# Output projection of a decoder layer taken by input blocks on row-centred weight tiles, with the mean of the second norm taken from its residual alone

## The chip, the cores and the metric

The kernel runs on all 8 NeuronCores of one Trainium2 chip. Each core computes its own block of 128 prompt rows and one sample group of 4 rows; no core waits for another. The metric is the device time of the slowest core in microseconds (us), as the median over runs. The engines are TensorE (PE; PEld is its weight load), VectorE (DVE), ScalarE (ACT), GpSimd (POOL) and SyncE (SP), which here issues the weight transfers.

## The reference, cut to what matters

```python
D_MODEL = 1024;  D_FF = 2816;  ALPHA = 2 ** 0.25

def layer_norm(x, g, b):
    mu  = mean(x, axis=-1)
    var = mean((x - mu)**2, axis=-1)
    return (x - mu) * rsqrt(var + 1e-5) * g + b

x   = LN1(ALPHA * x + 0.5 * SwiGLU_1(x))
y_a = stick_breaking_attention(q, k, v) @ w_proj_a
y_b = conv_module(conv_in)                      # ends in w_proj_b
mix = (sigmoid(g_a) * y_a + sigmoid(g_b) * y_b) @ w_out
x   = LN2(ALPHA * x + mix)
x   = LN3(ALPHA * x + 0.5 * SwiGLU_2(x))
```

The norms run over the 1024 features of a row. All inputs and outputs are fp32.

## The kernel before, in words

**Layout.** Activations lie with the features on the 128 partitions: a tile such as `x1o[128, 8, 132]` holds 8 blocks (`kb`) of 128 features, and 132 columns, the core's 128 prompt rows and 4 sample rows (`NQ`). A mean over features is therefore a sum over partitions and blocks; it is made by TensorE with the tile `avg`, whose entries are all 1/1024, and the result stands on every partition.

**Stages.** The program goes through six functions on each engine in turn: `ffa` and `ffb` (first feed-forward for two groups of rows), `gap` and `far` (first norm, keys, values and attention), `mix` (the two projections `w_proj_a`, `w_out` and the second norm), `ff2` (second feed-forward and third norm). Waits on counting semaphores are written out by hand; each engine does its instructions in the order of the code.

**Weights.** SP brings one tile of 128x1024 fp32 (512 KB) after the other in the order of `stream()`. In the last part of the stream (from the seventh tile of `w_proj_b` on: 2 of those, 8 `pa`, 8 `out`, then for each j of the 22 hidden blocks two `f2` and one `d2`) the tiles go round 11 places (`tail_places`, `place_free`): a tile is issued (L445) once the tile 11 earlier has been used, which `w_used` counts. The transfers of SP go out in order.

**Start.** While the first data is on its way TensorE runs 5 products on a tile of zeros, 240 columns each (L622; an fp32 product stands as two MATMUL records). Then the first two weight tiles are taken together by blocks as the blocks of `xa` are split (L630), and from L524 on come whole tiles.

**Mix.** `whole_linear` (L550) makes one output block of 128 features: 8 fp32 products, one for each input block, in one PSUM bank. After the 8 blocks of `w_proj_a` (`pa`) DVE makes `mixr[:, m]` from each (L1946 multiplies by a gate, L1948 adds the other branch). Then follow the 8 blocks of `w_out` (`out`), of which the first two are taken up to their last input block first. DVE adds each output block to ALPHA times the residual `x1o` as it is finished (L1952), and then comes the second norm: 8 products with `avg` (L570), subtraction of the mean in two halves on DVE (L584), squares on ACT (L597), 8 products with `avg` for the variance (L577), logarithm and exponential on ACT (L601, L603), 8 scalings on DVE (L591), 8 shifts on ACT to `x2` (L608). `keep_warm` (L1905) puts 3 and 4 products of 240 columns into the waiting times of TensorE.

**ff2.** For each j, TensorE makes two blocks (`f2`, gate and up) with `whole_linear` and then 8 products of `hidden_h[:, j]` with the 8 column blocks of tile `d2 j` (L1978), which add up over all j in PSUM banks 4 to 6. The third norm needs no mean of this sum: DVE has taken from each row of the `d2` tile its mean over the 1024 outputs (`centre_tile`: sum L2024, division L2026, subtraction L2028), and the residual is centred by a mean product (L1991) of a sum over the blocks that POOL has made (L1897). At the end DVE adds residual and sums in three parts (L2054), ACT squares each (L2007), TensorE takes the variance (L1995), and ACT logarithm and exponential.

**Residual.** The output of the first norm lies in DRAM (`x1_scratch`) during attention; ACT brings it back to `x1o` with one transfer (L1812) once the last attention scores are out, and `x1_moved` counts it.

## Time and profile before

| | |
|---|---|
| median of 3 runs | 1308.43 us (1308.41 to 1393.58) |
| the profiled execution: time | 1308.31 us |
| its span (slowest core, core 6) | 1306.5 us |
| spans of the 8 cores | 1303.3 to 1306.5 us |
| PE busy | 1287.8 us, 99% |
| DVE, ACT, POOL busy | 666.5, 486.6, 333.2 us |
| chain that ended last | PE 94%, DVE 3%, issue 1%, ACT 1% |

The span is the time from the first to the last instruction of one core; the time of an execution lies 1.8 us above it here. A row of the timeline gives the start in us, the time taken (of all merged instructions, from the first start to the last end), engine, line, operation, the tiles out<-in, the shape, the count, and in brackets the idle time before it and what ended it. The end of a matmul is modelled: a fresh one starts some 0.16 us before the one before it is said to end.

### The profile page before, as it was taken

What the parts mean: (1) busy time and instruction counts of PE and PEld (TensorE: products, weight loads), DVE (VectorE), ACT (ScalarE), POOL (GpSimd) and SP (SyncE); (2) the same over time, 40 slices, a digit from 0 to 9 for tenths busy, and PEclk for the clock granted to TensorE, in tenths of its full rate; (3) what the DMA queues carried; (4) which work ended last, traced back from release to release, by engine and by line L of the source; (5) the groups of instructions that cost most, each with busy time, mean ns of one, the idle gap of its engine ahead of it and who ended that gap; (6) DMA issues with size and microseconds to landing.
All of it is one profiled execution on the core that took longest, in us unless ns stands there. A gap on an engine that the chain in (4) does not pass through costs nothing.

```text
span 1306.5 us, 21873 instructions; the slowest of 8 cores (1303.3 to 1306.5 us)
## 1 busy us (share of the span) xinstructions
PE 1287.8 (99%) x9103; PEld 1250.9 (96%) x9103; DVE 666.5 (51%) x1134; ACT 486.6 (37%) x711; POOL 333.2 (26%) x176
## 2 busy tenths in 40 slices
PE   8999999999999999999999999999999999999997
PEld 8999999999999999999999998998998999999997
DVE  4224222223676785767851431468666877325443
ACT  5333442323553352533522322256435555301001
POOL 2655655457102001020034625213140000001000
PEclk8999999999999999999999999999999999999999
DMA  6653344342344342543474424112121212497992
GB/s 196 191 162 122 117 131 129 113 129 65 110 150 131 114 149 80 176 132 114 149 177 145 120 65 145 65 65 65 49 101 63 81 33 66 159 294 233 291 291 88
DMA packets 52345, 171.75 MB, mean 131 GB/s; under 512 B 7956, under 2 KB 10644, under 8 KB 52248
## 3 DMA queue, kind: packets, MB, share of 16 engines
q1 hardware_dynamic: 46448, 158.29, 38.1%
q0 software_dynamic: 2304, 8.39, 2.0%
q10 hardware_dynamic: 3496, 3.69, 1.4%
q8 instruction: 72, 1.18, 0.4%
q14 instruction: 25, 0.20, 0.1%
HBM read 167.92 MB, written 2.42 MB: 130 GB/s over the span
## 4 chain that ended last, share of the span: by engine, by line
PE 94%; DVE 3%; issue 1%; ACT 1%; DMA 0%; DVEq 0%; ACTq 0%
PE ps L524 39%; PE ps L846 11%; PE ps L550 9%; PE ps L651 7%; PE ps L537 4%; PE ps L1711 4%; PE ps L992 3%; PE ps L1702 3%; PE ps L1978 3%; PE ps L539 2%; PE ps L1506 1%; PE ps L630 1%; PE ps L1773 1%; PE ps L1757 1%; PE ps L1228 1%
## 5 line engine op out<-in xcount | busy, mean ns | idle before, releaser
L462 POOL TENSOR_TENSOR wl<-raw,wh 128x1024 fp32r<-128x1024 f32 x117 | 282.6, 2429 | 587.2 <-ACT wh L457 587.0
L457 ACT CAST wh<-raw 128x1024 fp32r<-128x1024 f32 x202 | 208.5, 1046 | 338.4 <-PE ps L524 121.3
L524 PE MATMUL ps<-xb,wh 128*128 128x320 f32 x1408 | 265.9, 311 | 0.0
L524 PEld LDWEIGHTS ps<-xb,wh 128*128 128x128 f32 x1408 | 220.3, 188 | 4.6 <-issue 4.0
L524 PE MATMUL ps<-xa,wh 128*128 128x388 f32 x800 | 207.0, 340 | 0.0
L524 PE MATMUL ps<-xb,wl 128*128 128x320 f32 x704 | 160.5, 309 | 0.0
L524 PEld LDWEIGHTS ps<-xa,wh 128*128 128x128 f32 x800 | 145.3, 188 | 0.0
L524 PE MATMUL ps<-xa,wl 128*128 128x388 f32 x400 | 135.3, 338 | 0.0
L462 DVE TENSOR_TENSOR wl<-raw,wh 128x1024 fp32r<-128x1024 f32 x85 | 103.2, 1223 | 39.6 <-ACT wh L457 39.2
L524 PEld LDWEIGHTS ps<-xb,wl 128*128 128x128 f32 x704 | 117.7, 188 | 0.0
L923 DVE TENSOR_TENSOR acc_b<-acc_b,ps 128x640 f32<-128x640 f32 x80 | 65.6, 821 | 98.1 <-PE ps L846 98.1
L846 PE MATMUL ps<-ghb,wh 128*128 128x320 f32 x320 | 99.5, 311 | 0.5 <-DVE acc_b L923 0.5
L846 PE MATMUL ps<-ghb,wl 128*128 128x320 f32 x320 | 98.9, 309 | 0.0
L846 PE MATMUL ps<-glb,wh 128*128 128x320 f32 x320 | 98.9, 309 | 0.0
L718 DVE SCALAR_TENSOR_TENSOR tma<-tma,ps 128x388 f32<-128x388 f32 x22 | 12.3, 559 | 146.5 <-PE ps L524 141.6
L1077 DVE SCALAR_TENSOR_TENSOR taps<-glu,wdw,taps 128x162 f32<-128x162 f32 x224 | 83.6, 449 | 0.0
L537 PE MATMUL ps<-xa,wh 128*128 128x264 f32 (+1 forms) x320 | 79.3, 338 | 0.0
L524 PEld LDWEIGHTS ps<-xa,wl 128*128 128x128 f32 x400 | 75.1, 188 | 0.0
L539 PE MATMUL ps<-xa,wl 128*128 128x132 f32 (+1 forms) x320 | 73.5, 230 | 0.0
L904 DVE SCALAR_TENSOR_TENSOR tmb<-tmb,ps 128x640 f32<-128x640 f32 x22 | 18.1, 821 | 92.5 <-PE ps L524 92.4
L699 DVE TENSOR_TENSOR acc_a<-acc_a,ps 128x388 f32<-128x388 f32 x88 | 48.2, 557 | 31.4 <-PE ps L651 31.4
L846 PEld LDWEIGHTS ps<-ghb,wh 128*128 128x128 f32 x320 | 60.1, 188 | 2.0 <-issue 1.0
(263 smaller groups left out, 2327.3 us busy)
## 6 DMA issues: line engine op xcount, KB each, us to landing
raw<-in_w_tiles SPq DMA_DIRECT2D x226, 512.0 KB, 4.3
w_ring<-in_w_tiles SPq DMA_DIRECT2D x66, 512.0 KB, 5.5
acc_b<-in_xb_t SPq DMA_DIRECT2D x8, 320.0 KB, 4.3
raw<-in_w_tiles SPq DMA_DIRECT2D x4, 256.0 KB, 7.6
acc_a<-in_xa_t ACTq DMA_DIRECT2D x4, 194.0 KB, 7.7
acc_a<-in_xa_t SPq DMA_DIRECT2D x4, 194.0 KB, 9.9
x_scratch<-cy ACTq DMA_DIRECT2D x1, 528.0 KB, 2.7
out_k_t<-ka ACTq DMA_DIRECT2D x1, 528.0 KB
```

The costliest lines, as they stand in the source:

```text
L457: act.copy(high(n), place(PLACE_OF[n])).then_inc(S["w_high"], 1)
L462: eng.tensor_tensor(low(n), place(PLACE_OF[n]), high(n).bitcast(F32), ALU.subtract) \
L524: mm = pe.matmul(out, w(n, kb * P, (kb + 1) * P), x[:, part, kb, cols], start=(kb == 0 and k == 0), stop=(kb == KB - 1 and k == 2))
L537: pe.matmul(out.rearrange("p (h n) -> p h n", h=2), high(n, kb * P, (kb + 1) * P), both, start=(kb == 0), stop=False, skip_group_check=True)
L539: mm = pe.matmul(out[:, 0:width], low(n, kb * P, (kb + 1) * P), both[:, 0, :], start=False, stop=(kb == KB - 1), skip_group_check=True)
L550: mm = pe.matmul(ps[:, bank, 0:NQ], whole(n, kb * P, (kb + 1) * P), x[:, kb, :], start=(kb == 0), stop=(kb == KB - 1), skip_group_check=True)
L651: mm = pe.matmul(ps[:, 4 + d % 4, 0:TA], w(n + k, d * P, (d + 1) * P), x[:, 2 * (g % 2) + k, :], start=(k == 0 and i == 0), stop=(k == 1 a ...
L699: dve.tensor_tensor(acc_a[:, d, :], acc_a[:, d, :], ps[:, 4 + d % 4, 0:TA], ALU.add) \
L846: mm = pe.matmul(ps[:, 2 * (d % 2) + c, 0:CH], w(n + k, d * P, (d + 1) * P), x[:, (2 * g + k) % 3, BOTH[c]], start=(k == 0 and i == 0), st ...
L923: dve.tensor_tensor(duo(acc_b[:, d, :]), duo(acc_b[:, d, :]), pset(d % 2), ALU.add) \
L1077: dve.scalar_tensor_tensor(out=dst, in0=src, scalar=wdw[:, i, j:j + 1], in1=dst, op0=ALU.mult, op1=ALU.add).then_inc(S["tap_done"], 1)
L1711: mm = pe.matmul(ps[:, bank, 0:2 * P], xb[:, x, kb, part * P:(part + 1) * P], w(tile, off, off + 2 * P), start=(kb == 0 and k == 0), stop= ...
```

## The change

1. `w_out` is stored as row tiles, `row_tiles` in place of `col_tiles`: tile kb holds the 128 input features of block kb and all 1024 outputs.
2. DVE takes from each row of each `out` tile its mean (`centre_rows`, the former `centre_tile` made general): tile m-1 behind the two instructions that make `mixr[:, m]`, the last behind all.
3. TensorE takes the `out` tiles by input blocks: 8 products for each kb, adding up in banks 4 to 6 over all kb. It waits for `row_cent` and `mix_done`.
4. POOL sums the 8 blocks of the residual `x1o` into `x2[:, 0]` (`mix_pool`), and one mean product of it goes between the `pa` tiles 5 and 6. DVE takes this mean from `x1o` in two halves before the residual is added.
5. Residual and sums are added in three parts, ACT squares three parts, and the variance product goes to bank 1. The 8 mean products (L570), the subtraction behind them (L584) and the 3 products of `keep_warm` between mean and variance are no longer there.
6. In ff2, POOL's sum of `x2` waits for `h_done` 1.
7. The number of products on zeros at the start goes from 5 to 8.

```diff
             pe.wait_ge(S["consts_set"], 1)
-            for _ in range(5):
+            for _ in range(8):
                 pe.matmul(ps[:, 7, 0:240], tma[:, 0, 0:P], tma[:, 0, 0:240], start=True, stop=True)
...
+        def mix_pool(pool):
+            pool.wait_ge(S["x1_moved"], 32)
+            for kb in range(1, KB):
+                if kb > 1:
+                    pool.wait_ge(S["resid_sum"], kb - 1)
+                pool.tensor_tensor(x2[:, 0, :], x1o[:, 0, :] if kb == 1 else x2[:, 0, :], x1o[:, kb, :], ALU.add) \
+                    .then_inc(S["resid_sum"], 1)
+
         def ff2_pool(pool):
+            pool.wait_ge(S["h_done"], 1)
...
+        def centre_rows(dve, what, t):
+
+            n, k = PLACE[what, t], t if what == "out" else KB + t
+            landed(dve, n)
+            total, mean = row_sum[:, k % 2:k % 2 + 1], row_mean[:, k % 2:k % 2 + 1]
+            dve.tensor_reduce(total, whole(n, 0, D), mybir.AxisListType.X, ALU.add).then_inc(S["row_sum"], 1)
+            dve.wait_ge(S["row_sum"], k + 1)
+            dve.tensor_scalar(mean, total, 1.0 / D, None, ALU.mult).then_inc(S["row_mean"], 1)
+            dve.wait_ge(S["row_mean"], k + 1)
+            dve.tensor_scalar(whole(n, 0, D), whole(n, 0, D), mean, None, ALU.subtract).then_inc(S["row_cent"], 1)
...
                 if m >= 4:
                     pe.wait_ge(S["mix_a"], m - 3)
                 whole_linear(pe, W_PA + m, m % 4, cy)
-            pe.wait_ge(S["mix_a"], KB - 2)
-            some, rest = range(KB - 1), range(KB - 1, KB)
-            for m in range(2):
-                whole_linear(pe, W_OUT + m, m, mixr, "mix_done", some)
-            for m in range(2):
-                whole_linear(pe, W_OUT + m, m, mixr, "mix_done", rest)
-            for m in range(2, KB):
-                if m < 4:
-                    pe.wait_ge(S["mix_a"], KB + m - 3)
-                else:
-                    pe.wait_ge(S["res_done"], m - 3)
-                whole_linear(pe, W_OUT + m, m % 4, mixr)
-            ln_pe(pe, 1, x1o, 6, "res_done", range(1, KB + 1))
-            keep_warm(pe, 3, 4)
-            ln_pe_var(pe, 1, 7, lsq)
-            keep_warm(pe, 4, 4)
+                if m == 5:
+                    pe.wait_ge(S["resid_sum"], KB - 1)
+                    pe.matmul(ps[:, 7, 0:NQ], avg[:, :], x2[:, 0, :], start=True, stop=True).then_inc(S["resid_mean"], 1)
+            for kb in range(KB):
+                n = W_OUT + kb
+                pe.wait_ge(S["row_cent"], kb + 1)
+                pe.wait_ge(S["mix_done"], kb + 1)
+                for d in range(KB):
+                    mm = pe.matmul(eight_sums(d), whole(n, d * P, (d + 1) * P), mixr[:, kb, :],
+                                   start=(kb == 0 and d % 3 == 0), stop=(kb == KB - 1), skip_group_check=True)
+                    if kb == KB - 1 and d in (2, 5):
+                        mm.then_inc(S["out_part"], 1)
+                mm.then_inc(S["w_used"], 1)
+            eight_var(pe, 1, 2)
+            pe.wait_ge(S["mix_a"], KB)
+            keep_warm(pe, 4, 0)
...
+        def third_squares(act, L):
+
+            for n, some in enumerate(THIRDS):
+                act.wait_ge(S["res_done" if L == 1 else "y_sum"], n + 1)
+                act.activation(lsq[:, some, :], x1o[:, some, :], ACT.Square).then_inc(S["ln_sq"], 1)
...
                 dve.tensor_tensor(mixr[:, m, :], mixr[:, m, :], sig_b[:, m, :], ALU.add).then_inc(S["mix_done"], 1)
+                if m:
+                    centre_rows(dve, "out", m - 1)
+            centre_rows(dve, "out", KB - 1)
             dve.wait_ge(S["x1_moved"], 32)
-            for m in range(KB):
-                dve.wait_ge(S["w_used"], W_OUT + m + 1)
-                dve.scalar_tensor_tensor(out=x1o[:, m, :], in0=x1o[:, m, :], scalar=ALPHA, in1=ps[:, m % 4, 0:NQ],
+            dve.wait_ge(S["resid_mean"], 1)
+            for half in HALVES:
+                dve.tensor_tensor(x1o[:, half, :], x1o[:, half, :],
+                                  ps[:, 7, 0:NQ].unsqueeze(1).broadcast_to([P, KB // 2, NQ]), ALU.subtract) \
+                    .then_inc(S["resid_cent"], 1)
+            dve.wait_ge(S["resid_cent"], 2)
+            for n, some in enumerate(THIRDS):
+                if n < 2:
+                    dve.wait_ge(S["out_part"], n + 1)
+                else:
+                    dve.wait_ge(S["w_used"], W_OUT + KB)
+                dve.scalar_tensor_tensor(out=x1o[:, some, :], in0=x1o[:, some, :], scalar=ALPHA, in1=third_sums(n),
                                          op0=ALU.mult, op1=ALU.add).then_inc(S["res_done"], 1)
-            ln_dve_centre(dve, 1, x1o, 6)
+            dve.wait_ge(S["ln_sq"], 4)
             for kb in range(KB):
                 ln_dve_scale(dve, 1, x1o, tlog[:, 1, :], kb)
...
-    for name, key in (("pb", "w_proj_b"), ("pa", "w_proj_a"), ("out", "w_out")):
+    for name, key in (("pb", "w_proj_b"), ("pa", "w_proj_a")):
         put(name, col_tiles(x[key][0]))
+    put("out", row_tiles(x["w_out"][0]))
```

`eight_sums(d)` is the former `down_sum(d)`: bank 4 + d // 3, columns (d % 3) * 132 on. `eight_var` is the variance of the third norm, now used for both. The rest renames counters.

## Rows read from the trace of the kernel before

**Rows 1.** Spans and granted clock of the cores: two of the eight.
```profile
core 3: 1305.8 us, clock 0.999
core 6: 1306.5 us, clock 0.997
```
**Rows 2.** Chain of waits that ended last, 1140 to 1185 us: start, us, what.
```profile
1170.45 1.81 PE ps L570 x16
...
1173.72 2.07 PE ps L577 x16
```
**Rows 3.** Timeline of PE over the output projection: its first group, its last.
```profile
1155.89 1.74 PE L550 MATMUL ps<-mixr,w_ring 128*128 128x132 f32 x14
...
1163.09 7.36 PE L550 MATMUL ps<-mixr,w_ring 128*128 128x132 f32 x64
```
**Rows 4.** Timeline of DVE and ACT over the mix stage.
```profile
1145.45 0.29 DVE L1946 TENSOR_TENSOR mixr<-sig_a,ps 128x132 f32<-128x132 f32 x1
1145.77 0.29 DVE L1948 TENSOR_TENSOR mixr<-mixr,sig_b 128x132 f32<-128x132 f32 x1
...
1172.29 1.32 DVE L584 TENSOR_TENSOR x1o<-x1o,ps 128x528 f32<-128x528 f32 x2 [1.51 <-PE ps L570]
...
1176.23 0.31 ACT L603 ACTIVATE tlog<-tlog 128x132 f32<-128x132 f32 x1
```
**Rows 5.** Timeline of the kernel's end: last `d2` products, variance, exponential.
```profile
1293.66 3.76 PE L1978 MATMUL ps<-hidden_h,w_ring 128*128 128x132 f32 x32
...
1297.60 2.07 PE L1995 MATMUL ps<-lsq,avg 128*128 128x132 f32 x16 [0.17 <-ACT lsq L2007]
...
1300.11 0.31 ACT L603 ACTIVATE tlog<-tlog 128x132 f32<-128x132 f32 x1
```
**Rows 6.** Timeline of DVE in ff2: the centring of one `d2` tile.
```profile
1182.25 1.21 DVE L2024 TENSOR_REDUCE row_sum<-w_ring 128x1 f32<-128x1024 f32 x1
1183.50 0.15 DVE L2026 TENSOR_SCALAR row_mean<-row_sum 128x1 f32<-128x1 f32 x1
1183.69 0.75 DVE L2028 TENSOR_SCALAR w_ring<-w_ring,row_mean 128x1024 f32<-128x1024 f32 x1
```
**Rows 7.** Line 445 (weight transfers) in two stretches, and SP's timeline: issues, landing.
```profile
L445 SPq DMA_DIRECT2D w_ring<-in_w_tiles x4: 328/592/1161, 1134.6 to 1136.7; - x4
DMA to landing us min/median/max: 5.4/6.9/7.7
...
L445 SPq DMA_DIRECT2D raw<-in_w_tiles x2: 327/327/327, 1138.4 to 1141.7; - x2
DMA to landing us min/median/max: 6.1/6.6/7.2
...
1144.83 0.33 SPq L445 DMA_DIRECT2D raw<-in_w_tiles  x1
```
**Rows 8.** The residual's return: ACT's issue, KB and landing; POOL's adds in ff2.
```profile
1131.84 0.34 ACTq L1812 DMA_DIRECT2D x1o<-x_scratch  x1
...
x1o<-x_scratch ACTq DMA_DIRECT2D x1, 528.0 KB, 4.5
...
1178.47 3.89 POOL L1897 TENSOR_TENSOR mixr<-mixr,x 128x132 f32<-128x132 f32 x6
```
**Rows 9.** Start of core 6: timeline, and two stretches (PEclk is third from last).
```profile
1.09 3.90 PE L622 MATMUL ps<-tma 128*128 128x240 f32 x10 [1.09 <-POOL eps L2098]
8.81 1.02 PE L630 MATMUL ps<-xa,wh 128*128 128x388 f32 x2 [3.82 <-DVE xa L707]
14.22 0.69 DVE L478 TENSOR_TENSOR wl<-raw,wh 128x512 fp32r<-128x512 f32 x1
20.01 0.51 PE L524 MATMUL ps<-xa,wh 128*128 128x388 f32 x2
...
9.60:12.80 3.20, 3.20 (x11) 3.07 (x11) 1.32 (x4) 1.25 (x3) 0.00 (x0) 0.50 0.94 247
14.60:15.00 0.40, 0.40 (x4) 0.40 (x3) 0.40 (x2) 0.40 (x2) 0.00 (x0) 0.97 0.22 92
```

More of the change, by code:

```diff
@@ new lines, in mix_pe, with eight_var @@
+            eight_var(pe, 1, 2)
+            pe.wait_ge(S["mix_a"], KB)
+            keep_warm(pe, 4, 0)
+        def eight_var(pe, bank, first):
+            pe.wait_ge(S["resid_cent"], 2)
+            for kb in range(KB):
+                if kb % 3 == 0:
+                    pe.wait_ge(S["ln_sq"], first + kb // 3)
+                mm = pe.matmul(ps[:, bank, 0:NQ], avg[:, :], lsq[:, kb, :], start=(kb == 0), stop=(kb == KB - 1))
+            mm.then_inc(S["ln_var"], 1)
+        def third_squares(act, L):
+            for n, some in enumerate(THIRDS):
+                act.wait_ge(S["res_done" if L == 1 else "y_sum"], n + 1)
+                act.activation(lsq[:, some, :], x1o[:, some, :], ACT.Square).then_inc(S["ln_sq"], 1)
@@ L1974, in down @@
                 n = PLACE["d2", j]
-                pe.wait_ge(S["d2_cent"], j + 1)
+                pe.wait_ge(S["row_cent"], KB + j + 1)
                 pe.wait_ge(S["h_done"], j + 1)
                 for d in range(KB):
-                    mm = pe.matmul(down_sum(d), whole(n, d * P, (d + 1) * P), hidden_h[:, j % 3, :],
+                    mm = pe.matmul(eight_sums(d), whole(n, d * P, (d + 1) * P), hidden_h[:, j % 3, :],
                                    start=(j == 0 and d % 3 == 0), stop=(j == FT - 1), skip_group_check=True)
@@ L1989, in ff2_pe @@
                 if j == 2:
-                    pe.wait_ge(S["x2_sum"], KB - 1)
-                    pe.matmul(ps[:, 7, 0:NQ], avg[:, :], mixr[:, 0, :], start=True, stop=True).then_inc(S["x2_mean"], 1)
-            for kb in range(KB):
-                if kb % 3 == 0:
-                    pe.wait_ge(S["ln_sq"], 4 + kb // 3)
-                mm = pe.matmul(ps[:, 1, 0:NQ], avg[:, :], lsq[:, kb, :], start=(kb == 0), stop=(kb == KB - 1))
-            mm.then_inc(S["ln_var"], 1)
+                    pe.wait_ge(S["resid_sum"], 2 * (KB - 1))
+                    pe.matmul(ps[:, 7, 0:NQ], avg[:, :], mixr[:, 0, :], start=True, stop=True).then_inc(S["resid_mean"], 1)
+            eight_var(pe, 1, 5)
         def ff2_act(act):
@@ L2004, in ff2_act @@
             nc.scalar.preload_act_table_set("natural_log_exp_and_others")
-            for n, some in enumerate(THIRDS):
-                act.wait_ge(S["y_sum"], n + 1)
-                act.activation(lsq[:, some, :], x1o[:, some, :], ACT.Square).then_inc(S["ln_sq"], 1)
+            third_squares(act, 2)
             ln_act_rstd(act, 2, 1, tlog[:, 0, :], tlog[:, 1, :])
@@ L2014, in ff2_act @@
             act.dma_start(O["y_t"][:, HALVES[0], :], x2[:, HALVES[0], :]).then_inc(S["out_saved"], 16)
-        THIRDS = (slice(0, 3), slice(3, 6), slice(6, KB))
         def ff2_dve(dve):
-            def centre_tile(j):
-                n = PLACE["d2", j]
-                landed(dve, n)
-                total, mean = row_sum[:, j % 2:j % 2 + 1], row_mean[:, j % 2:j % 2 + 1]
-                dve.tensor_reduce(total, whole(n, 0, D), mybir.AxisListType.X, ALU.add).then_inc(S["d2_sum"], 1)
-                dve.wait_ge(S["d2_sum"], j + 1)
-                dve.tensor_scalar(mean, total, 1.0 / D, None, ALU.mult).then_inc(S["d2_mean"], 1)
-                dve.wait_ge(S["d2_mean"], j + 1)
-                dve.tensor_scalar(whole(n, 0, D), whole(n, 0, D), mean, None, ALU.subtract).then_inc(S["d2_cent"], 1)
-            centre_tile(0)
+            centre_rows(dve, "d2", 0)
             for j in range(FT):
@@ L2052, in ff2_dve @@
                     dve.wait_ge(S["w_used"], W_END)
-                width = (some.stop - some.start) * NQ
-                dve.scalar_tensor_tensor(out=x1o[:, some, :], in0=x1o[:, some, :], scalar=ALPHA,
-                                         in1=ps[:, 4 + n, 0:width].rearrange("p (d n) -> p d n", n=NQ),
+                dve.scalar_tensor_tensor(out=x1o[:, some, :], in0=x1o[:, some, :], scalar=ALPHA, in1=third_sums(n),
                                          op0=ALU.mult, op1=ALU.add).then_inc(S["y_sum"], 1)
```

31 lines of the change are left out of this document (18 added, 13 removed).

## The prediction

> **What bounds the kernel now.** I read the spans of the cores first: core 6 is the slowest at 1306.5 us, core 3 follows 0.7 us behind [rows 1]. The page shows PE busy for 99% of the span, and 94% of the chain that ended last lies on PE, so only two kinds of edit can shorten the run: one that takes products away or makes them faster, and one that closes a place where PE stands or fills its time with `keep_warm`. The timeline of PE over the output projection shows no gap: its 128 MATMUL records (64 products) run from 1155.89 to 1170.45 [rows 3], 14.4 us between first and last start, or 0.225 us a product. Behind them the chain goes through the 8 mean products and the variance products at 1173.72 [rows 2], and the exponential ends at 1176.54 (1176.23 + 0.31) [rows 4]. From the last product of the projection to the exponential it is thus 1176.54 - 1170.45 = 6.1 us, in which the chain depends on DVE and ACT in turn. This is the stretch that the change attacks; a second one is the start, where TensorE's clock is low.
>
> **The second norm's chain.** The new chain behind the last product is add in three parts, three squares, variance, logarithm, exponential. The kernel already has this chain, operation for operation and shape for shape, at its end. There the last `d2` product ends at 1297.42 (1293.66 + 3.76), the variance products begin 0.17 us after the first square lets them, at 1297.60, and last 2.07, and the exponential ends at 1300.42 [rows 5]: 3.0 us. The variance products there run without a break, so neither the second nor the third square holds them up, and the last two products of the sum are no bound either. Saved: 6.1 - 3.0 = 3.1 us. What stands behind the exponential (8 scalings, 8 shifts, the first up tile) is unchanged, and the 4 `keep_warm` products stand behind the variance as before, so the same stretch follows 3.1 us earlier.
>
> **The extra mean product.** One product with `avg` now stands between `pa` tiles 5 and 6, where PE has no gap: +0.225 us. It waits for POOL's seven adds. The residual's transfer is issued at 1131.84 and such a one lands 4.5 us later, at 1136.3; six adds take 3.89 us [rows 8], with one more (0.6) they end near 1141. PE comes to this product at about 1155.7 - 2 x 1.8 = 1152. The wait costs nothing, with 11 us to spare. POOL has no other work left in its program there. In ff2 POOL now starts at `h_done` 1, behind the first two up blocks, and has its sum some 3.6 + 0.6 + 4.5 = 8.7 us into the stage (blocks at 1.8 us); PE asks for it behind 8 up blocks and 3 `d2` tiles, 19.8 us into it. Nothing.
>
> **The projection itself.** Still 64 products of 132 columns with 64 weight loads; the `d2` products have the same form and write to the same places, and 32 of their records take 3.76 us [rows 5], the same 0.225 us a product. Nothing. PE starts it at 1155.89 + 0.225 = 1156.1 and wants block kb at 1156.1 + 1.8 kb, the last at 1168.7.
>
> **DVE's centring, the cost that could spoil it.** One centring takes from 1182.25 to 1184.44 (1183.69 + 0.75), 2.2 us [rows 6]; the pair that makes `mixr[:, m]` takes from 1145.45 to 1146.06, 0.6 us [rows 4]. A step of both is 2.8 us, while PE uses 1.8 us a block. So DVE is the slower of the two, and what counts is its head start. It ends the pair of m = 1 at 1146.06 and tile 0 at 1148.3; tile k ends at 1148.3 + 2.8 k, and the last has no pair ahead of it: 1167.3. PE wants tile 0 at 1156.1, 7.8 us later than it is ready, tile 6 at 1166.9 against 1165.1, tile 7 at 1168.7 against 1167.3. The smallest reserve is 1.4 us: no wait. The two halves of the residual's centring (1.32 us by the like instructions [rows 4]) end at 1168.6; the first third of the sums is out after 3 products of the last block, 1169.4. Reserve 0.8 us: nothing. DVE also holds the pairs that free PSUM banks for the `pa` products. The tightest is tile 7, which begins near 1154.1 and needs the gate product of m = 3; that comes behind the centring of tile 1, at about 1151.4. Nothing. Mixing the steps this way, the last `mixr` comes at 1162.9, before tile 7 wants it.
>
> **Landing of the `out` tiles.** DVE now touches tile k at 1146.1 + 2.8 k, PE before at 1155.9 + 1.8 m. Tile 0 is the last of four issues that end at 1136.7, and they land at most 7.7 us later: 1144.4. Tiles 1 and 2 are issued at 1138.4 and 1141.7 and land at most 7.2 us later, 1145.6 and 1148.9; tile 3 at 1144.83 [rows 7], with the largest latency of these rows 1152.5. DVE wants them at 1146.1, 1148.9, 1151.7 and 1154.5. From there each release (a `pa` tile used, every 1.8 us) is quicker than DVE's 2.8. No transfer is late; 1.7 us is the least reserve. SP's order and its number of transfers are the same. A used `out` tile frees its place 0 to 1.6 us earlier or 0.2 us later than now, and the tiles it frees are wanted 20 us later.
>
> **The products on zeros.** Five of them take 3.90 us and PE then stands 3.82 us until the first block at 8.81 [rows 9]. Eight end, at 0.78 us each, by about 7.3 us, inside this gap, so they delay nothing on core 6. What they can bring: core 6 works on its first block at a granted clock of 0.50, the 1.2 GHz level, from 9.60 to 12.80, and is at 2.4 GHz only from 14.6 on [rows 9]. Bounds: nothing at all, as a clock that has fallen in the gap falls again; and, if the clock is high from the first block, what the data allows. The second weight halves are split at 14.91 (14.22 + 0.69); from there 21 products remain, at 0.17 us each (two records of 0.34 overlapping by half give the 0.51 of the row at 20.01 [rows 9]), so whole tiles would begin at 18.5 instead of 20.0: 1.5 us. That is an outer end: core 3, with 0.7 us less to lose [rows 1], has to gain as well. I take 0.4 us, nearer to nothing: a gap of about 1.5 us stays ahead of the block, and the one row there is, behind a gap of 3.8 us, has the clock low.
>
> The Trainium skill (TensorE: Matmul & The Clock Gate, "What's actually happening") says that the low clock is the default, that activity releases it and idleness brings it back, and that the point of the change depends on where the first product falls, so it moves from run to run. By this rule more zeros need not help where a gap is left; the trace agrees so far, with 0.50 on core 6 after its 3.82 us gap.
>
> **Sum.** -3.1 + 0.2 - 0.4 = -3.3 us against the profiled execution's 1308.31: 1305.0. That execution lies 0.1 us below the median of 1308.43, so the forecast for the median is 1305.1.
>
> **Rivals.**
> - *The zeros bring nothing.* The clock falls in what is left of the gap on at least one late core. For: the low clock seen now behind a gap. Against: the gap shrinks from 3.8 to about 1.5 us. -2.9 us: 1305.5. This is the outcome that the page's rule named above would give.
> - *The zeros bring all.* Every late core meets its first block at the high clock; about 1.2 us, between core 6's 1.5 and the 0.7 that separates it from core 3 plus something on that core: 1304.3.
> - *POOL's adds slide under the centring.* If the residual landed some 8 us late, POOL's seven adds would run beside DVE's centring. If each held DVE up for one add, 7 x 0.6 = 4.2 us less 1.4 us of reserve, 2.8 us would come back: 1307.9. Against: 4.5 us of landing, and 1131.84 is early.
> - *DVE's chain becomes the bound and the kernel is slower.* The place is the last `out` tiles: each centring runs beside a DMA stage at full rate and behind `landed`. The reserve of 1.4 us and the gain of 3.3 us are used up at 4.7 us, that is 0.6 us more for each of 8 tiles. If the sum over a row took double (1.2 us more a tile), the chain would be 9.6 us later, PE would wait 8.2, and the time would be 1308.4 + 8.2 - 3.3 = 1313.3. Against it: 22 centrings in ff2 run under the same weight stream at 2.2 us.
> - *The stretch closes only in part*, for instance because the mean products and their `keep_warm` covered something that is late next (the squares, or PE starting slowly without them). Half of 3.1 us would be left: 1306.8. Against: the kernel's end does the same without them.
>
> **How the numbers follow.** Forecast (mix gain whole, 0.2 to 0.8 at the start) 0.42; zeros bring nothing 0.28; zeros bring all 0.13; half closed 0.08; POOL under DVE 0.04; slower 0.03; anything else 0.02. The range takes the first three and the edge of the half-closed case: from 1303.9, where the outer end of the start stands (1308.4 - 2.9 - 1.5 = 1304.0) with little beside it, to 1306.3; it leaves out about 0.16. A change of 2% is 26 us, about what a measurement of this kernel can tell from no change; no case comes near. Within 2%: 0.97; faster 0.01; slower 0.02, for what no case here describes.
>
> **What would show it.** On the page of the changed kernel: from the end of the last `out` product to the end of the exponential 3.0 us (right) or more (wrong); the `out` group on PE without a gap, from about 1156 less the start's gain, to 14.4 us later, with `row_cent` never its releaser; the last subtraction on DVE 1.4 us before PE begins its last block; POOL's seven adds done near 1141; PE's ff2 stage as long as before. At the start, the granted clock of the stretch 9.6 to 12.8 us on core 6 and on core 3 decides between the first two rivals and the forecast. Wrong would be a wait of PE on DVE inside the `out` group, a wait of DVE on a weight transfer, or a start of whole tiles later than 20.0 us.

## The result

The changed kernel takes 1305.63 us (median of 14 runs, 1304.64 to 1471.07) against 1308.49 (14 runs): 2.9 us less. The ratio is 0.9979 with a 95% interval of 0.9972 to 0.9986, so 1.8 to 3.7 us. The profiled execution took 1305.11 us, against 1308.31 before: 3.2 us less. The comparisons leave out runs in which one die is held at a lower clock; that explains the 1471. Nothing here comes near 2%. The measured median lies 0.5 us above the forecast of 1305.1 and inside its range of 1303.9 to 1306.3.

The page after, first its busy times, then its chain:

```profile
PE 1286.7 (99%) x9089; PEld 1249.3 (96%) x9089; DVE 681.4 (52%) x1153; ACT 487.4 (37%) x712; POOL 336.0 (26%) x183
...
PE 94%; DVE 3%; issue 1%; ACT 1%; DMA 0%; DVEq 0%; ACTq 0%
```

The chain that ended last lies on PE for 94%, as before. DVE is busy for 14.9 us more (681.4 against 666.5), mostly the eight centrings, and no product waits for it.

The timeline of PE over the mix stage (core 7, the slowest of this profile), to be laid beside [rows 3] and [rows 2]:

```profile
1144.54 7.81 PE L550 MATMUL ps<-cy,w_ring 128*128 128x132 f32 x68
1152.19 0.39 PE L1952 MATMUL ps<-x,avg 128*128 128x132 f32 x2
1152.42 3.76 PE L550 MATMUL ps<-cy,w_ring 128*128 128x132 f32 x32
1156.02 1.96 PE L1958 MATMUL ps<-mixr,w_ring 128*128 128x132 f32 x16
1157.82 5.56 PE L1958 MATMUL ps<-mixr,raw 128*128 128x132 f32 x48
1163.22 7.36 PE L1958 MATMUL ps<-mixr,w_ring 128*128 128x132 f32 x64
1170.85 2.04 PE L1973 MATMUL ps<-lsq,avg 128*128 128x132 f32 x16 [0.27 <-ACT lsq L1980]
1172.72 1.78 PE L1914 MATMUL ps<-wdw,avg 128*128 128x240 f32 x8
1174.68 7.88 PE L550 MATMUL ps<-x,w_ring 128*128 128x132 f32 x64 [0.18 <-ACT x L608]
1182.40 1.96 PE L2032 MATMUL ps<-hidden_h,raw 128*128 128x132 f32 x16
```

The `out` products (L1958) stand without a gap from 1156.02 to 1170.58. The added mean product (L1952) moves the `pa` products behind it by 0.23 us. And the variance products follow 0.27 us behind the last `out` product, where 3.3 us lay between before.

DVE and ACT around it, and POOL's two sums:

```profile
1163.81 1.21 DVE L1921 TENSOR_REDUCE row_sum<-w_ring 128x1 f32<-128x1024 f32 x1
1165.06 0.15 DVE L1923 TENSOR_SCALAR row_mean<-row_sum 128x1 f32<-128x1 f32 x1
1165.25 0.75 DVE L1925 TENSOR_SCALAR w_ring<-w_ring,row_mean 128x1024 f32<-128x1024 f32 x1
1165.91 1.31 DVE L2001 TENSOR_TENSOR x1o<-x1o,ps 128x528 f32<-128x528 f32 x2
1169.57 1.50 DVE L2010 SCALAR_TENSOR_TENSOR x1o<-x1o,ps 128x396 f32<-128x396 f32 x3 [2.35 <-PE ps L1958]
1173.74 2.22 DVE L591 SCALAR_TENSOR_TENSOR x1o<-x1o,lnp,tlog 128x132 f32<-128x132 f32 x8 [2.67 <-ACT tlog L603]
...
1173.33 0.31 ACT L603 ACTIVATE tlog<-tlog 128x132 f32<-128x132 f32 x1
1174.13 2.48 ACT L608 ACTIVATE x<-x1o,lnp 128x132 f32<-128x132 f32 x8 [0.49 <-DVE x1o L591]
...
1135.19 0.47 POOL L1897 TENSOR_TENSOR x<-x1o 128x132 f32<-128x132 f32 x1 [159.54 <-DMA x1o<-x_scratch]
1135.74 3.17 POOL L1897 TENSOR_TENSOR x<-x,x1o 128x132 f32<-128x132 f32 x6
```

The last tile is centred at 1166.0, while PE begins its last block at 1163.22 + 3 x 1.8 = 1168.6: 2.6 us of reserve (the expectations below say 1168.8 and 2.8, which is 0.2 too much). The exponential ends at 1173.64, 3.06 us behind the last product, against 6.1 us before [rows 3, 4]. The 8 scalings of L591 take 2.22 us, and PE's first four `f2` blocks behind them (gate and up of j = 0 and 1) 7.88; before they took 2.64 and 8.09 (core 6 of that profile):

```profile
1176.58 2.64 DVE L591 SCALAR_TENSOR_TENSOR x1o<-x1o,lnp,tlog 128x132 f32<-128x132 f32 x8 [2.97 <-ACT tlog L603]
1177.52 8.09 PE L550 MATMUL ps<-x,w_ring 128*128 128x132 f32 x64
```

POOL's sum is done at 1138.9, 13 us ahead of the product that wants it.

In all, the slowest cores of the two profiled executions differ by 3.03 us in the norm, less 0.23 for the mean product, by 0.2 us behind the exponential (told below) and by 0.16 us at the start (whole tiles from 19.85 us on in core 7, from 20.01 in core 6 before [rows 9]): 3.16 of the 3.2 us.

### The profile page after: what moved, and what is told of

Its sections match the earlier page's. It is cut to its first block, busy times and chain, and to the rows that moved or that the text cites. A ratio compares the mean times of both kernels' runs of the same rounds, so it can differ in the third digit from the quotient of the medians.

```text
span 1303.3 us, 21876 instructions; the slowest of 8 cores (1300.3 to 1303.3 us)
## 1 busy us (share of the span) xinstructions
PE 1286.7 (99%) x9089; PEld 1249.3 (96%) x9089; DVE 681.4 (52%) x1153; ACT 487.4 (37%) x712; POOL 336.0 (26%) x183
## 4 chain that ended last, share of the span: by engine, by line
PE 94%; DVE 3%; issue 1%; ACT 1%; DMA 0%; DVEq 0%; ACTq 0%
PE ps L524 39%; PE ps L846 11%; PE ps L550 8%; PE ps L651 7%; PE ps L537 4%; PE ps L1711 4%; PE ps L992 3%; PE ps L1702 3%; PE ps L2032 3%; PE ps L539 2%; PE ps L1506 1%; PE ps L1958 1%; PE ps L630 1%; PE ps L1773 1%; PE ps L1757 1%
## 5 line engine op out<-in xcount | busy, mean ns | idle before, releaser
L524 PE MATMUL ps<-xb,wh 128*128 128x320 f32 x1408 | 265.9, 311 | 0.0
L524 PEld LDWEIGHTS ps<-xb,wh 128*128 128x128 f32 x1408 | 220.3, 188 | 4.6 <-issue 4.0
L524 PE MATMUL ps<-xa,wh 128*128 128x388 f32 x800 | 207.0, 340 | 0.0
L524 PE MATMUL ps<-xb,wl 128*128 128x320 f32 x704 | 160.5, 309 | 0.0
L524 PEld LDWEIGHTS ps<-xa,wh 128*128 128x128 f32 x800 | 145.3, 188 | 0.0
L524 PE MATMUL ps<-xa,wl 128*128 128x388 f32 x400 | 135.3, 338 | 0.0
L524 PEld LDWEIGHTS ps<-xb,wl 128*128 128x128 f32 x704 | 117.7, 188 | 0.0
L524 PEld LDWEIGHTS ps<-xa,wl 128*128 128x128 f32 x400 | 75.1, 188 | 0.0
```

The source lines that it names most:

```text
L524: mm = pe.matmul(out, w(n, kb * P, (kb + 1) * P), x[:, part, kb, cols], start=(kb == 0 and k == 0), stop=(kb == KB - 1 and k == 2))
```

## The experiments

Beside the time, three numbers are used that need fewer runs. The first is the span averaged over all 8 cores of all counted runs ("mean core"). By the spread from run to run its standard error is 0.04 to 0.11 us, and 0.2 to 0.3 in the two rows marked "chip held". The kernel before stood at 1305.09, 1305.41 and 1305.09 on three chips, so kernels measured on different chips are compared by their distance from it. The second number is the lag: from the end of the last L478 on DVE (both second weight halves are split) to the first L524 on PE (whole tiles begin), averaged over the cores of one profile. The third is the rest: a core's span less the start of its whole tiles, and of the 8 cores of a profile the least. It leaves out all that happens at the start. All three are worked out from the spans and timelines.

```
kernel                 zeros  median us  kernel before   mean core   that of before   mean lag     rest
before                   5    1308.49        -              -             -              4.28  1286.14
changed                  8    1305.63     1308.49        1302.06          -              3.90  1283.24
changed, 5 zeros         5    1305.80     1308.54        1302.11       1305.09           4.26  1283.24
before, 8 zeros          8    1308.40     1308.54        1304.84       1305.09           3.92  1286.17
changed, mean kept       8    1308.23     1308.54        1304.56       1305.09           4.08  1285.80
variance rounded         8    1303.54     1308.54        1300.25       1305.09           3.87  1281.78
sum twice                8    1313.04     1308.94        1309.09       1305.41           4.10  1289.92
sum half more            8    1308.99     1308.94        1304.85       1305.41           4.40  1285.67
gap filled              11    1306.59     1308.94        1302.36       1305.41           3.89  1283.26
sum early                8    1306.71     1308.94        1302.62       1305.41           4.08  1283.42
changed, again           8    1305.42     1308.60        1301.94       1305.09           3.87  1283.26
no warm, again           8    1306.10     1308.60        1302.21       1305.09           4.04  1283.24
no zeros (chip held)     0    1334.35     1335.56        1326.75       1329.48           4.38        -
no warm (chip held)      8    1330.87     1335.56        1326.03       1329.48           4.01        -
```

**Five zeros with the rest of the change.**

```diff
-            for _ in range(8):
+            for _ in range(5):
```

> The changed kernel with 5 products on zeros in place of 8. Theory A: nearly all of the gain lies in the mix stage, and the zeros only bring each core to the point where the data sets the pace; that is worth about 0.4 us to a mean core, and less to the slowest one, whose data comes late. Then the time is 1305.6 to 1306.1 us. The lag from the second weight half being split (end of the last L478 on DVE) to the first whole tile on TensorE (L524) averages 4.1 to 4.4 us over the cores, against 3.90 in the changed kernel and 4.28 in the one before. Theory B: the zeros carry 0.4 us or more of the gain on the slowest core. Then 1306.2 or above, and the same lag.

Measured: 1305.80 us, ratio to the kernel before 0.9979 (0.9971 to 0.9988), the same ratio as with 8. Mean core 2.98 us below before, lag 4.26. The rest is 1283.24 us with 5 zeros and with 8, 2.90 us below the kernel before. Theory A holds: the gain is that of the stages behind the start.

**Eight zeros with nothing else of the change.**

```diff
-            for _ in range(5):
+            for _ in range(8):
```

> The kernel before with 8 products on zeros in place of 5. Theory A: 1308.0 to 1308.5 us, at most 0.4 below the kernel before; mean lag (last L478 end to first L524) 3.9 us, against 4.28. Theory B: 1307.8 or lower. A lag above 4.1 us would say that the zeros do not hold the clock and that the profile of the changed kernel was luck.

Measured: 1308.40 us, ratio 0.9998 (0.9988 to 1.0007): no change that the time can show, and the interval, from 1.6 us less to 0.9 us more, does not rule out 0.4 us on the slowest core. The mean core gains 0.25 us, about four standard errors of the difference. The lag falls from 4.28 to 3.92 as expected, but 3.92 is a good draw: over the ten profiles with 8 zeros it is 4.03 in the mean, 0.24 us less than the 4.27 of the two with 5.

**The mean step kept.** Products by input blocks and the add in three parts, but with the full mean of the sum. The centring of the `out` tiles, POOL's sum and the extra mean product are left out; the 8 zeros and the later sum of POOL in ff2 stay. The edit, cut to its main places:

```diff
-                pe.wait_ge(S["row_cent"], kb + 1)
+                tile_ready(pe, n)
...
+            for kb in range(KB):
+                if kb % 3 == 0:
+                    pe.wait_ge(S["res_done"], kb // 3 + 1)
+                mm = pe.matmul(ps[:, 7, 0:NQ], avg[:, :], x1o[:, kb, :], start=(kb == 0), stop=(kb == KB - 1))
+            mm.then_inc(S["resid_mean"], 1)
+            keep_warm(pe, 3, 0)
             eight_var(pe, 1, 2)
```

> The changed kernel with the projection by input blocks and the add in three parts, but with no centring of the out tiles and no mean from the residual alone: 8 mean products, 3 warm products and a subtraction (in three parts) stand between the add and the squares again. Theory A (the gain is the mean step itself): from the last product to the end of the exponential 5.5 to 6.2 us, time 1308.0 to 1308.7. Rival (the order by input blocks and the three parts give much of it by themselves): 1306.2 to 1307.5.

Measured: 1308.23 us, ratio 0.9997 (0.9988 to 1.0007). Its PE timeline, and the end of its exponential on ACT:

```profile
1163.49 7.36 PE L1947 MATMUL ps<-mixr,w_ring 128*128 128x132 f32 x64
1170.69 1.96 PE L1955 MATMUL ps<-x1o,avg 128*128 128x132 f32 x16
1172.49 1.38 PE L1906 MATMUL ps<-wdw,avg 128*128 128x240 f32 x6
1173.88 2.07 PE L1967 MATMUL ps<-lsq,avg 128*128 128x132 f32 x16
...
1176.39 0.31 ACT L603 ACTIVATE tlog<-tlog 128x132 f32<-128x132 f32 x1
```

From 1170.85 to 1176.70 are 5.85 us, against 6.09 before and 3.06 in the changed kernel. So the new order of the products and the three parts give 0.24 us of the stretch by themselves; what pays is that no mean of the sum is needed. Against the changed kernel the rows say 5.85 - 3.06 - 0.23 = 2.56 us, the rest says 1285.80 - 1283.24 = 2.56, and the mean core 1304.56 - 1302.06 = 2.50.

**A second row sum on each `out` tile.** The added sum goes to an unused place; the output is unchanged.

```diff
+            if what == "out":
+                dve.tensor_reduce(tlog[:, 0, t:t + 1], whole(n, 0, D), mybir.AxisListType.X, ALU.add)
             dve.tensor_reduce(total, whole(n, 0, D), mybir.AxisListType.X, ALU.add).then_inc(S["row_sum"], 1)
```

> The changed kernel with each row sum of an out tile (1.21 us) made once more into an unused place: 8 centrings longer by 1.2 us. In the changed kernel the last tile is centred at about 1166.0 us while TensorE begins its last block at 1168.8, a reserve of 2.8 us. Theory A (DVE's chain lies under that reserve and nothing else hangs on it): the chain comes 9.7 us later, TensorE waits 6.9 us less what the pairs for the banks shift, time 1312 to 1313. Rival (DVE has more room, as it can begin earlier, or TensorE's waits overlap with its own): 1310 or less.

Measured: 1313.04 us, ratio to before 1.0032 (1.0021 to 1.0043). PE's timeline over the last four `out` blocks:

```profile
1165.39 2.07 PE L1960 MATMUL ps<-mixr,w_ring 128*128 128x132 f32 x16 [0.92 <-DVE w_ring L1927]
1169.15 2.07 PE L1960 MATMUL ps<-mixr,w_ring 128*128 128x132 f32 x16 [1.69 <-DVE w_ring L1927]
1172.91 2.07 PE L1960 MATMUL ps<-mixr,w_ring 128*128 128x132 f32 x16 [1.70 <-DVE w_ring L1927]
1176.14 2.07 PE L1960 MATMUL ps<-mixr,w_ring 128*128 128x132 f32 x16 [1.17 <-DVE w_ring L1927]
```

The group began at 1157.10 and would have ended 14.56 us later, at 1171.66 (as in the changed kernel, 1156.02 to 1170.58); it ended at 1178.21. That is 6.55 us late, from 4 waits. It adds up: the second sum costs 1.13 us from start to start, 9.0 us over 8 tiles; less the reserve of 2.6 that is 6.4, and the last block, which PE takes up again after a wait, lasts 2.07 us and not 1.96. In each such wait PE begins 0.05 us behind DVE's last subtraction. This is the prediction's slower rival made to happen, and it takes the place that was named: the last tiles. The forecast for it, 4.9 us over the kernel before, had a wait of 8.2 us; measured are 4.1 us over it.

**Half a row sum more.** The same edit over 512 of the 1024 columns.

> The changed kernel with one more sum over half a row of each out tile, 0.65 us by the length of the full one, so 5.2 us over 8 tiles. Theory A, a reserve of 2.8 us and behind it one for one: 2.4 us over the changed kernel, 1307.9 to 1308.4. Rival (no sharp reserve, cost in proportion to the added work): half of what the run with the full second sum costs.

Measured: 1308.99 us, ratio 0.9998 (0.9987 to 1.0008), that is 2.5 us above the changed kernel by the mean core (1304.85 less the 0.32 us by which the kernel before stood higher on this chip, against 1302.06) and 2.43 us by the rest. The median misses the expected 1307.9 to 1308.4 by 0.6 us; the kernel before stood 0.45 us higher here than in the first measurement. The waits:

```profile
1164.49 3.76 PE L1960 MATMUL ps<-mixr,w_ring 128*128 128x132 f32 x32
1169.37 2.07 PE L1960 MATMUL ps<-mixr,w_ring 128*128 128x132 f32 x16 [1.11 <-DVE w_ring L1927]
1172.07 2.07 PE L1960 MATMUL ps<-mixr,w_ring 128*128 128x132 f32 x16 [0.63 <-DVE w_ring L1927]
```

Blocks 4 and 5 run without a wait, 6 and 7 wait 1.7 us; the group ends at 1174.14, 2.3 us behind 1157.30 + 14.56. The added sum was 0.60 us from start to start, 4.7 to 4.8 us in all; less the reserve of 2.6, and with 0.1 us for the last block as above, that is 2.3. The threshold is sharp: 2.6 us free, then one for one. Half of the cost of the full second sum would have been 3.3.

**The rest of the gap filled.**

```diff
+            pe.wait_ge(S["w_high"], 1)
+            for _ in range(3):
+                pe.matmul(ps[:, 7, 0:240], tma[:, 0, 0:P], tma[:, 0, 0:240], start=True, stop=True)
             for kb in range(KB):
                 pe.wait_ge(S["xa_lo"], kb + 1)
```

> The changed kernel with 3 more products on zeros, which wait for the first half weight tile's high part (about 1.2 us ahead of the first real product) and so fill what is left of the gap on late cores too. Theory A: with 8 products the lag from the last L478 to the first L524 is already at its floor of 3.87 us on most cores, and the slowest core is set by the arrival of its data: time 1305.4 to 1305.8, lag 3.87 on all cores. Rival (the clock still falls on late cores in many runs and costs the slowest one): 1305.2 or less.

Measured: 1306.59 us, ratio 0.9977 (0.9967 to 0.9986). Lag 3.89, at most 3.97 on one core. Mean core 3.05 us below before, as in the changed kernel (3.15 in its second measurement). The median misses theory A's 1305.4 to 1305.8 by 0.8 us, of which the kernel before, higher on this chip, makes up 0.45. The floor of the lag is reached and no gain follows for the slowest core, as theory A says; but its reason, that late data sets the slowest core, holds only in part. In this profile the slowest core is core 2, whose whole tiles began early, at 18.29 us. It lost its time later: 1.8 us in a wait of PE for POOL at 33 us, and most of what remains where the granted clock fell once more, near 840 us. Such a fall stands on 15 of the 96 cores of the 12 profiles on undisturbed chips, and in six of the 12 it is on the slowest core. Two cores of the profile with rounded variance products, 1 with it and 2 without, show its price:

```profile
834.60:838.00 3.40, 3.40 (x14) 3.31 (x14) 1.68 (x4) 1.61 (x4) 0.00 (x0) 0.55 1.01 408
834.60:838.00 3.40, 3.40 (x24) 3.35 (x24) 1.68 (x4) 1.66 (x4) 0.00 (x0) 1.00 1.01 400
```

The clock (third from last) is 0.55 and 1.00, and PE makes 14 records and 24. PE was busy all the time before; it had come out of 16 products of 8 columns each (832.07 to 833.9), which both cores make. The rest of core 1 is 1.7 us above the mean of the others. Why it falls on one core and not on the other is open. Zeros at the start do not reach it.

**POOL's sum in ff2 released early.**

```diff
         def ff2_pool(pool):
-            pool.wait_ge(S["h_done"], 1)
```

> The changed kernel with POOL's sum of x2 in ff2 released by x2_done alone, as before, beside DVE's 8 scalings. Theory A: the 8 scalings take 2.64 us again in place of 2.22 and the shifts 2.69 in place of 2.48, and the first two up blocks on TensorE 8.09 in place of 7.88: 0.15 to 0.2 us longer. Rival: the shorter scalings have another cause (the order of the squares), and the time and these rows stay as in the changed kernel.

Measured: 1306.71 us, ratio 0.9981 (0.9971 to 0.9991); mean core 2.79 us below before, 0.26 less of a gain than in the gap-filled kernel on the same chip. The lag differs by 0.19 us between those two profiles, so the mean core alone does not show it. The rest does, 1283.42 against 1283.24 to 1283.26, and so do the rows (DVE, ACT and PE behind the exponential):

```profile
1173.94 2.64 DVE L591 SCALAR_TENSOR_TENSOR x1o<-x1o,lnp,tlog 128x132 f32<-128x132 f32 x8 [2.67 <-ACT tlog L603]
...
1174.33 2.69 ACT L608 ACTIVATE x<-x1o,lnp 128x132 f32<-128x132 f32 x8 [0.49 <-DVE x1o L591]
...
1174.88 8.09 PE L550 MATMUL ps<-x,w_ring 128*128 128x132 f32 x64 [0.17 <-ACT x L608]
```

All three stand as before the change, to the hundredth. The 64 records of the last row are the four `f2` blocks that the expectation calls two. The wait on `h_done` is worth 0.2 us.

**No zeros, and no warm products behind the variance.** Both ran on a chip that held every core down for stretches, those of the kernel before too.

```diff
-            for _ in range(8):
+            for _ in range(0):
```

> The changed kernel with no product on zeros, so that the first block meets a clock that no product has raised. The mean lag from the last L478 to the first L524 was 4.27 us with 5 products and 3.9 to 4.1 with 8, over a floor of 3.87. Theory A (the zeros only buy back what the clock costs in the first block, up to what the data allows): mean lag 4.3 to 5.0 us, time 0.2 to 0.8 us above the changed kernel. Rival (the data alone sets the start): lag and time as with 8, within 0.2 us.

```diff
             eight_var(pe, 1, 2)
-            pe.wait_ge(S["mix_a"], KB)
-            keep_warm(pe, 4, 0)
```

> The changed kernel without the 4 warm products behind the variance of the second norm. TensorE then stands 1.9 us, from the last variance product to the first up product. Theory A: the granted clock stays high over a stand of that length, the 4 products lie wholly beside ACT and DVE, and the time stays within 0.2 us. Rival: the clock falls in ff2 and its first products run at half rate, 1 us or more longer.

Measured: 1334.35 us without zeros, ratio 0.9979 (0.9956 to 1.0003), lag 4.38 in one profile, at the lower end of theory A's; and 1330.87 without the warm products, ratio 0.9960 (0.9944 to 0.9976). With spreads of 1.3 to 2.6 us over such runs neither time says anything of 0.2 us. The pair that was run again, on another chip:

> The changed kernel without the 4 warm products once more, beside the changed kernel itself: on the chip of the earlier run every core, those of the kernel before too, was held at a granted clock of 0.81 for stretches, so that no time of it stands beside the others. Theory A: the 4 products lie wholly beside ACT and DVE, and this run and the one of the changed kernel agree within 0.2 us in the mean over cores. Rival (the low clock of the other chip followed from TensorE's activity, which the 4 products add to): here, at full clock, no difference either, but 0.3 us or more wherever the clock is held down.

> The changed kernel itself, as a control on the same chip and against the same runs of the kernel before: 2.6 to 3.2 us below them at full clock; mean lag from the last L478 to the first L524 of 3.9 to 4.1 us.

Measured: 1306.10 us without the warm products, ratio 0.9981 (0.9972 to 0.9990); 1305.42 us for the changed kernel, ratio 0.9975 (0.9966 to 0.9985). Mean core 1302.21 against 1301.94, which is 0.27 us where 0.2 at most was expected. It lies at the start: the lag of the two profiles differs by 0.17, and the rest is 1283.24 us without the warm products and 1283.26 with them. PE's wait and the granted clock (third from last) in the stretch of the wait and behind it:

```profile
1170.40 2.04 PE L1971 MATMUL ps<-lsq,avg 128*128 128x132 f32 x16 [0.27 <-ACT lsq L1978]
1174.23 7.87 PE L550 MATMUL ps<-x,w_ring 128*128 128x132 f32 x64 [1.79 <-ACT x L608]
...
1172.00:1175.00 3.00, 1.21 (x10) 1.04 (x9) 1.71 (x7) 2.00 (x7) 0.00 (x0) 1.00 0.64 253
1175.00:1180.00 5.00, 5.00 (x43) 5.00 (x43) 3.98 (x8) 2.72 (x6) 0.93 (x2) 1.00 0.38 108
```

PE stands 1.79 us and the clock stays at 1.00; the first four `f2` blocks take 7.87 us, as with the warm products (7.88). These have no effect here that can be seen. Whether they matter where the chip is held down is open: 0.9960 stands there beside no run of the changed kernel.

**Variance products in rounded fp32: the version that beats both.** The squares and the 1/1024 are rounded here; what that does to the precision of the output is not shown.

```diff
-            lsq = sb("lsq", [P, KB, NQ], F32, c)
+            lsq = sb("lsq", [P, KB, NQ], F32R, c)
+            avg_r = sb("avg_r", [P, P], F32R, c)
...
         def mix_act(act):
+            act.wait_ge(S["const_in"], 16 * len(CONSTS))
+            act.copy(avg_r[:, :], avg[:, :]).then_inc(S["avg_set"], 1)
...
-                mm = pe.matmul(ps[:, bank, 0:NQ], avg[:, :], lsq[:, kb, :], start=(kb == 0), stop=(kb == KB - 1))
+                mm = pe.matmul(ps[:, bank, 0:NQ], avg_r[:, :], lsq[:, kb, :], start=(kb == 0), stop=(kb == KB - 1))
```

> The changed kernel with the squares and the averaging tile of the second and third norm in rounded fp32 (fp32r), so that a variance product is one pass and not two. In both norms the 8 variance products run without a break, 2.04 us from first start to last end, and the squares are done 0.7 us into them. If the products are the bound: each norm 0.7 to 0.9 us shorter, 1303.9 to 1304.3. Rival (the third square and what follows it are the bound right behind): 0.3 us or less for each norm, 1305.0 or above.

Measured: 1303.54 us (5 runs, 1302.90 to 1304.00), ratio to before 0.9962 (0.9949 to 0.9976), 5.0 us less than before and 2.1 less than the changed kernel. The second norm and, after the dots, the third:

```profile
1162.24 7.36 PE L1959 MATMUL ps<-mixr,w_ring 128*128 128x132 f32 x64
1169.87 1.28 PE L1975 MATMUL ps<-lsq,avg_r 128*128 128x132 f32 x8 [0.27 <-ACT lsq L1982]
1171.59 0.31 ACT L604 ACTIVATE tlog<-tlog 128x132 f32<-128x132 f32 x1
...
1288.88 3.76 PE L2036 MATMUL ps<-hidden_h,w_ring 128*128 128x132 f32 x32
1292.90 1.29 PE L1975 MATMUL ps<-lsq,avg_r 128*128 128x132 f32 x8 [0.26 <-ACT lsq L1982]
1294.63 0.31 ACT L604 ACTIVATE tlog<-tlog 128x132 f32<-128x132 f32 x1
```

From the last product to the end of the exponential are 2.30 us in each norm, against 3.06 and 3.05: the products were the bound, and 0.76 us of their 0.9 is saved. That is 1.5 us, and the rest says the same: 1283.24 - 1281.78 = 1.46. The time falls by 2.1 us and the mean core by 1.8; what is above 1.5 lies at the start or on single cores, and comes from no more than 5 runs. Now the second square holds the products up: it ends at 1170.32 on ACT, and the fourth product starts at 1170.38, 0.26 us behind the third (1170.12), where products without a wait follow one another in 0.11. The third square ends at 1170.63, ahead of the seventh product.

## Why the prediction was right, and where its sizes were off

- *The chain behind the last product.* Forecast 6.1 to 3.0 us, measured 3.06; shown by the run with the mean kept (5.85 us, and 2.5 us of the mean core's gain of 3.0 gone). Reading the same chain off the kernel's own end gave the size.
- *The mean product.* +0.225 forecast, 0.23 measured (1152.19 to 1152.42). POOL's sum was ready 2 us sooner than forecast: the residual was there by 1135.2 and not 1136.3, and POOL's adds took 3.17 us for six, not 3.89 as in [rows 8].
- *DVE's chain.* No wait of PE on it, as forecast, and none of its own on a weight transfer; but the reserve was put at 1.4 us and is 2.6: a step of centring and pair is 2.64 us from start to start (1163.81 for the last sum, 1161.17 for the pair before), and I added up durations (2.8), which count the overlap of two DVE instructions twice. The two runs with more sums confirm 2.6: 9.0 - 2.6 = 6.4 us and 4.8 - 2.6 = 2.2, and 0.1 for the last block, against 6.55 and 2.3 measured.
- *POOL in ff2.* This term was put at nothing and is a gain of 0.2 us. I asked only whether POOL's sum would come too late, and not whom it had disturbed where it stood: the scalings had 342/349/555 ns (least, median, most) beside POOL's adds, and have 349/350/356 without them. The Trainium skill (SBUF — State Buffer, "Who interferes with whom") says that a VectorE instruction with two inputs in SBUF contends with a GpSimd instruction that reads SBUF; the trace agrees, with L591 (two SBUF inputs) slowed and the shift on ACT behind it.
- *The zeros.* This is the term that was mis-sized. I took 0.4 us off the slowest core, with 1.5 as the end. Measured: 0.25 us off the mean core (0.24 off the mean lag), and nothing that shows in the time (0.9998 alone; the same 0.9979 with 5 or with 8), which leaves the slowest core's share open within about 1 us. Two steps were off. The end, "what the data allows", was too far: 21 products of 0.17 us are 3.6 us, while they take 0.18 each (16.07 to 19.85 on core 7), and the floor of the lag in every profile is 3.87; that leaves core 6 before 5.10 - 3.87 = 1.2. And I sized the term by core 6 of one profile, as if the slowest core were the one that the clock had hit at the start. In the profile after it is core 7, whose data came late: it has the second halves split only at 15.97 us, where core 6 before had them at 14.91. In six of the 12 profiles it is a core that began its whole tiles early, at 17.4 to 18.9 us.

```profile
15.29 0.68 DVE L478 TENSOR_TENSOR wl<-raw,wh 128x512 fp32r<-128x512 f32 x1
...
19.85 0.51 PE L524 MATMUL ps<-xa,wh 128*128 128x388 f32 x2
...
10.40:13.40 3.00, 3.00 (x11) 3.00 (x10) 0.56 (x1) 0.39 (x2) 0.00 (x0) 0.50 0.89 267
14.00:15.00 1.00, 0.97 (x6) 0.69 (x5) 1.00 (x3) 1.00 (x3) 0.00 (x0) 1.00 0.43 173
```

These rows of core 7 (DVE, PE, two stretches with the clock third from last) show it: the granted clock was 0.50 from 10.4 to 13.4 us, after eight zeros, and the lag is still 3.88, since PE had caught up with its earlier blocks before the last weight half arrived. On core 6 before, the clock came back at 14.6 us [rows 9], also ahead of the last half at 14.91, but PE still had earlier blocks to do, and the lag was 5.10. So what the clock costs is what is left of that arrear when the last data comes. The sign that the prediction named, the clock from 9.6 to 12.8 us on cores 6 and 3 of the changed kernel, decides between the rivals only in part:

```profile
9.60:12.80 3.20, 2.04 (x11) 1.49 (x10) 1.67 (x3) 2.17 (x5) 0.00 (x0) 1.00 0.94 304
9.60:12.80 3.20, 3.20 (x11) 3.20 (x11) 1.26 (x3) 0.79 (x2) 0.00 (x0) 0.51 0.94 265
```

Core 6 has the high clock, behind a stand of 0.70 us; core 3 has the low one, behind a stand of 2.31 us, and so have cores 1 and 7. The rival "the zeros bring nothing" named this mechanism. It came on three of the eight cores, and cost them no more than 0.15 us of lag here. In other profiles with 8 zeros it cost more: 2.1 us on core 5 of the run with half a sum more, behind a stand of 3.13 us (lag 6.0). The Trainium skill (TensorE: Matmul & The Clock Gate, "What's actually happening"), whose rule the prediction set beside this rival, says that idleness brings the low clock back. The trace agrees in part: the three cores with the low clock had stood 1.67 to 2.31 us and four with the high one 0.7 us or less, but core 5 stood 2.83 us and kept it, and the fall near 840 us came on a PE that was busy.

- *The sum.* -3.3 us forecast, -2.9 by the medians, -3.2 by the profiled executions, -3.15 by the mean core of the second measurement. Without the zeros the forecast was -2.9, and the rest of a core fell by 2.90. That the two agree so closely is in part luck: the gain of 0.2 by POOL, put at nothing, fills what the chain gave less than forecast and what the rows leave over. The interval of the time, 1.8 to 3.7 us, holds the forecast's 3.3 and the 2.9 of the rival without a gain from the zeros, whose 1305.5 lies nearer to the measured 1305.63; the time alone does not tell them apart.
- *The rivals.* The slower one needed 4.7 us of delay by the forecast; by the runs it is 2.6 us of reserve and the gain of 2.9 to 3.2, 5.5 to 5.8. The run with 4.8 us more sum gave back 2.5 us, and the doubled sum went past the kernel before. POOL's adds did not slide under the centring (its sum was done at 1138.9, the first centring began at 1145.9), and the stretch closed whole.

## What to carry to other kernels

Where a norm follows a product, its mean can be taken out ahead: centre the weight rows and the residual on engines that stand idle, and the chain behind the last product loses a whole round through TensorE and VectorE. Look whether the kernel has the shorter chain elsewhere, as its rows give the gain to a tenth of a microsecond. An engine that feeds another by slower steps costs nothing up to its head start and one for one behind it; work the head start out from start to start. Warming the clock pays only as far as TensorE would otherwise be in arrears when the last data of the first block arrives. Before a gain is put on the slowest core, look in more than one profile which core that is and where it lost its time. And a step that is moved for another reason may pay by whom it no longer disturbs.

## What the runs showed of the hardware

- The lag from data to whole tiles has a floor of 3.85 to 3.88 us, met on 69 of the 112 core profiles (8 cores, 14 profiles) with 0 to 11 zeros, and the mean over cores is 4.38 (one profile, on the chip that was held), 4.27 (two), 4.03 (ten) and 3.89 us (one) for 0, 5, 8 and 11 zeros. With 8 zeros single cores still had 4.7 to 6.0.
- The granted clock of a stretch can be missing from the record. Core 3 of the kernel before reads

```profile
9.60:12.80 3.20, 3.20 (x11) 3.20 (x11) 1.13 (x3) 0.64 (x2) 0.00 (x0) 1.00 0.87 231
```

that is 1.00, but PE makes 11 records in 3.20 us without a pause, as core 6 does at 0.50 [rows 9], and single ones take 0.53 us, where they take 0.34 from 13.6 us on. So a clock of 1.00 is to be held against the length of the products. [rows 9] and the two stretches of the changed kernel above agree with theirs.
- A chip can hold all cores at a third level, between the two. In the profile of the first run without warm products all eight cores stood at 0.81 or 0.82 from 1175 to 1180 us; core 1 was:

```profile
1170.00:1175.00 5.00, 5.00 (x44) 5.00 (x43) 4.79 (x11) 0.00 (x0) 0.00 (x0) 0.91 0.93 283
1175.00:1180.00 5.00, 5.00 (x40) 5.00 (x38) 3.74 (x6) 0.00 (x0) 0.00 (x0) 0.81 0.88 268
```

It is 0.81 while PE was fully busy, and it comes with 27 us more for the kernel before than on the other chips. The Trainium skill (TensorE: Matmul & The Clock Gate, "Seeing it yourself") speaks of a current limit that holds a die at 13/16 once three of its cores run dense products; 13/16 is 0.81, as measured, but the other chips here ran the same work on eight cores at 1.00.
- The wait for the second square is most of what keeps the rounded variance products at 1.28 us for 8: at 0.11 us from start to start and 0.27 for the last one they would take 1.1.
